# Order of transposes, transfers and weight splits at three places of a two-layer encoder kernel

**Trace summary.** How to read it: one execution, slowest core, us unless ns; L and a number is a source line. 1 busy time by engine, 2 the same in 40 slices (tenths; PEclk the granted TensorE clock), 3 DMA queues, 4 the chain that set the end, 5 groups by cost and what they waited for, 6 DMA issues and landing times.

```text
span 816.6 us, 11325 instructions
## 1 busy us (share of the span) xinstructions
PE 791.9 (97%) x4193; PEld 672.9 (82%) x4193; DVE 539.2 (66%) x747; ACT 408.9 (50%) x747; POOL 142.2 (17%) x212
## 2 busy tenths in 40 slices
PE   6998999999999999999989999999999999999997
PEld 5987888888778888888879778888877888888885
DVE  4878867566785665565567787676576755566564
ACT  5746534444474445444466574444336644444552
POOL 1885000001231111100115430000031201111110
PEclk9999999999999999999989999999999999999999
DMA  7747532334636555665328383332346465565531
GB/s 239 237 140 250 171 111 81 104 106 151 206 127 226 169 169 186 205 205 193 98 61 282 135 302 105 104 104 76 135 142 205 165 206 174 186 204 171 174 119 51
DMA packets 68461, 132.19 MB, mean 162 GB/s; under 512 B 2842, under 2 KB 10564, under 8 KB 68164
## 3 DMA queue, kind: packets, MB, share of 16 engines
q1 hardware_dynamic: 68276, 131.12, 47.9%
q10 hardware_dynamic: 144, 0.52, 0.2%
HBM read 130.59 MB, written 1.05 MB: 161 GB/s over the span
## 4 chain that ended last, share of the span: by engine, by line
PE 87%; DVE 8%; ACT 3%; DMA 1%; issue 1%; SPq 0%; POOLq 0%; POOL 0%; ACTq 0%; DVEq 0%
PE acc L1204 16%; PE acc L1206 16%; PE acc L1205 16%; PE tp L1459 6%; PE sc L1459 6%; PE acc L1312 5%; PE tp L1181 4%; PE acc L1238 4%; PE sc L1280 3%; DVE w_lo L873 3%; PE tp L1461 3%; PE sc L1461 3%; ACT s_both L619 1%; ACT w_hi L596 1%; DVE qT_a L937 1%; PE sc L1445 1%
## 5 line engine op out<-in xcount | busy, mean ns | idle before, releaser
L873 DVE TENSOR_TENSOR w_lo<-raw,w_hi 128x1024 fp32r<-128x1024 f32 (+3 forms) x256 | 308.0, 1223 | 156.9 <-ACT w_hi L596 155.5
L596 ACT CAST w_hi<-raw 128x1024 fp32r<-128x1024 f32 (+3 forms) x256 | 251.1, 995 | 187.5 <-PE acc L1206 117.8
L1204 PE MATMUL acc<-w_hi,s_both 128*128 128x512 f32 (+2 forms) x352 | 135.2, 384 | 1.4 <-DVE w_lo L873 1.0
L1204 PE MATMUL acc<-w_hi,s_hi 128*128 128x512 f32 (+1 forms) x328 | 128.2, 391 | 3.2 <-DVE w_lo L873 3.0
L1206 PE MATMUL acc<-w_hi,s_both 128*128 128x512 f32 (+2 forms) x352 | 131.2, 373 | 0.0
L1205 PE MATMUL acc<-w_lo,s_both 128*128 128x512 f32 (+2 forms) x352 | 131.2, 373 | 0.0
L1206 PE MATMUL acc<-w_hi,s_lo 128*128 128x512 f32 (+1 forms) x328 | 126.7, 386 | 0.0
L1205 PE MATMUL acc<-w_lo,s_hi 128*128 128x512 f32 (+1 forms) x328 | 126.5, 386 | 0.0
L484 POOL TENSOR_TENSOR tok<-k_b 128x512 f32<-128x512 f32 x32 | 37.0, 1160 | 266.5 <-ACT k_b L670 244.7
L1204 PEld LDWEIGHTS acc<-w_hi,s_both 128*128 128x128 f32 x352 | 66.3, 188 | 13.9 <-DVE w_lo L873 2.6
L1206 PEld LDWEIGHTS acc<-w_hi,s_both 128*128 128x128 f32 x352 | 66.2, 188 | 11.7
(11 more groups left out here) (169 smaller groups left out, 1107.3 us busy)
## 6 DMA issues: line engine op xcount, KB each, us to landing
raw<-in_w_mlp_in SPq DMA_DIRECT2D x32, 1024.0 KB, 5.4
raw<-in_w_mlp_out SPq DMA_DIRECT2D x32, 1024.0 KB, 5.0
raw<-in_w_in SPq DMA_DIRECT2D x24, 1024.0 KB, 5.4
raw<-in_w_oa SPq DMA_DIRECT2D x8, 1024.0 KB, 5.0
raw<-in_w_out SPq DMA_DIRECT2D x8, 1024.0 KB, 4.9
raw<-in_w_ob SPq DMA_DIRECT2D x4, 1024.0 KB, 5.0
raw<-in_w_in SPq DMA_DIRECT2D x4, 768.0 KB, 4.9
raw<-in_w_in SPq DMA_DIRECT2D x4, 576.0 KB, 6.3
```

The costliest lines, as they stand in the source:

```text
L596: s.copy(split_view(w_hi, p), raw_view(p)).then_inc(hi_ready, 1)
L873: v.tensor_tensor(split_view(w_lo, p), raw_view(p), split_view(w_hi, p).bitcast(F32), ALU.subtract)\
L1204: mm(banks[t][:, 0:N], h[:, kk, tk], wh[:, k, :], start=(start and k == 0), stop=False)
```

**Old kernel.**

| what | value |
|---|---|
| median of 3 runs | 817.43 us (817.23 to 818.51) |
| the profiled execution: its own time | 818.57 us |
| the profiled execution: span of the trace | 816.6 us |
| PE (matmul) busy | 791.9 us, 97% |
| DVE (VectorE) busy | 539.2 us, 66% |
| ACT (ScalarE) busy | 408.9 us, 50% |
| POOL (GpSimd) busy | 142.2 us, 17% |
| chain of work that ended last | PE 87%, DVE 8%, ACT 3%, DMA 1%, issue 1% |

**Computes.**

```python
u = rms_norm(x, g_mix_pre)
qa, ka, va, cq, ckv, ga, gb = jnp.split(u @ w_in, IN_OFFSETS, axis=-1)
qa, ka = apply_rope(qa, cos_a, sin_a), apply_rope(ka, cos_a, sin_a)
y_a = swa_sink_attention(qa, ka, va, sinks)              # 16 heads on 2 key heads, window of 2 chunks
qb = rms_norm(cq, q_norm) @ w_uq                         # its rope part is turned by the angle too
kv = rms_norm(ckv, kv_norm) @ w_ukv
y_b = mla_attention(qb, kb, vb)                          # 8 heads, causal over chunks of 64
mixed = sigmoid(ga + b_gate[0]) * (y_a @ w_oa) + sigmoid(gb + b_gate[1]) * (y_b @ w_ob)
x = x + rms_norm(mixed @ w_out, g_mix_post)
h = square(relu(rms_norm(x, g_mlp_pre) @ w_mlp_in)) @ w_mlp_out
x = x + rms_norm(h, g_mlp_post)
```

**Patch.** At the meeting of the two layers, TensorE turns `x` of tile 0 after the first k-block of the last piece rather than after that piece (`within_last`), and ScalarE and VectorE split the next layer's first two weight pieces and the turned `x` between the two halves of tile 1's sums. At the start, only the first gain vector, half of `x` of tile 0 and the first weight piece are transferred first; the other gains, the angles and the tables follow inside layer 0, and ScalarE loads the table of Exp first, then that of Sin, then that of Exp again. In both layers, the keys are turned before the first `uq` product and copied out by ScalarE, and the two halves of q are turned one product apart; VectorE splits a weight piece inside its rotation of q. In `first_product` the two lo·hi parts of tile 0 are moved apart.

```diff
-            sp.dma_start(pos_i[:, :], pos_d[0].rearrange("(t p) -> p t", p=P),
-                         allow_slow_non_contiguous=True).then_inc(pos_loaded, 16)
-            sp.dma_start(x[:, 0, :], x_d[0, 0:P, :]).then_inc(x_loaded[0], 16)
-            for src, (c, n) in zip((g_mix_pre, g_mlp_pre, q_norm, kv_norm), GAINS):
-                sp.dma_start(gain_rows[DEPTH * c:DEPTH * (c + n), :],
-                             src.rearrange("l (k p) -> (l k) p", p=P)).then_inc(gains_loaded, 16)
+            sp.dma_start(gain_rows[:, :], g_mix_pre.rearrange("l (k p) -> (l k) p", p=P)).then_inc(gains_loaded, 16)
+            sp.dma_start(x[:, 0, 0:COL], x_d[0, 0:P, 0:COL]).then_inc(x_half, 16)
+            for k0, k1 in (piece_rows(0), piece_rows(1)):
+                sp.dma_start(raw[:, 0, k0 * BQL:k1 * BQL].rearrange("p (k n) -> p k n", k=k1 - k0),
+                             w_in[0][k0 * P:k1 * P, C_CQ:C_CQ + BQL].rearrange("(k p) n -> p k n", p=P))\
+                    .then_inc(first_loaded if k0 == 0 else raw_full[0], 16)
+                if k0 == 0:
+                    sp.dma_start(x[:, 0, COL:D], x_d[0, 0:P, COL:D]).then_inc(x_loaded[0], 16)
...
-                        load(pos, n, w[h * COL:(h + 1) * COL, c0:c0 + N], wait=n != 6)
+                        if l > 0 or n > 0:
+                            load(pos, n, w[h * COL:(h + 1) * COL, c0:c0 + N], wait=n != 6)
...
+            def tables():
+                made = Steps(pool, table_step)
+                pool.wait_ge(sines, 2)
+                made.link(g.tensor_tensor(cost[:, :, :], turns[:, :, :], turns[:, :, :], ALU.mult))
+                made.link(g.tensor_scalar(cost[:, :, :], cost[:, :, :], -2.0, 1.0, ALU.mult, ALU.add))
+                g.tensor_scalar(sint[:, :, 0, :], sint[:, :, 1, :], -1.0, None, ALU.mult).then_inc(tables_ready, 1)
+                pool.wait_ge(tables_ready, 1)
...
+                if l == 0:
+
+                    pool.wait_ge(rstd_ready, 3 * TT)
+                    tables()
...
-            act.wait_ge(angles, 1)
-            s.activation(sint[:, :, 1, :], ang[:, :, :], ACT.Sin).then_inc(sines, 1)
-            s.activation(turns[:, :, :], ang[:, :, :], ACT.Sin, scale=0.5).then_inc(sines, 1)
-
-
-            act.wait_ge(x_loaded[0], 16)
+            act.wait_ge(freq_ready, 1)
+            s.activation(neg_m[:, 0:1], freq[:, 0:1], ACT.Exp).then_inc(warm, 1)
+            act.wait_ge(x_half, 16)
             act.dma_start(x[:, 1, :], x_d[0, P:2 * P, :]).then_inc(x_loaded[1], 16)
-
-
-            act.wait_ge(sines, 2)
-            s.activation(neg_m[:, 0:1], turns[:, 0, 0:1], ACT.Exp)
+            for src, (c, n) in list(zip((g_mix_pre, g_mlp_pre, q_norm, kv_norm), GAINS))[1:]:
+                act.dma_start(gain_rest[DEPTH * (c - KD):DEPTH * (c - KD + n), :],
+                              src.rearrange("l (k p) -> (l k) p", p=P)).then_inc(rest_loaded, 16)
+            act.dma_start(pos_i[:, :], pos_d[0].rearrange("(t p) -> p t", p=P),
+                          allow_slow_non_contiguous=True).then_inc(pos_loaded, 16)
+
+            def take_sines():
+                act.wait_ge(angles, 1)
+                s.activation(sint[:, :, 1, :], ang[:, :, :], ACT.Sin).then_inc(sines, 1)
+                s.activation(turns[:, :, :], ang[:, :, :], ACT.Sin, scale=0.5).then_inc(sines, 1)
+                act.wait_ge(sines, 2)
+                s.activation(neg_m[:, 0:1], turns[:, 0, 0:1], ACT.Exp)
...
-                state[0] = 0
-                act.wait_ge(gains_now, pos.count(1, 1))
-                turned_hi(pos, ("x", 0, 0))
-                hi(pos, 0)
+                if l == 0:
+                    act.wait_ge(gains_now, 1)
+                    turned_hi(pos, ("x", 0, 0))
+                    hi(pos, 0)
...
+                if l == 0:
+                    take_sines()
...
+                    if c == 0:
+                        hi(pos, 23)
+                        act.wait_ge(tp_full, pos.count(NF, FILL[("kA",)] + 1))
+                        b = bank(("kA",))
+                        for g in range(AKV):
+                            for t in range(TT):
+                                ins = s.copy(kT_a[0:AD, g, A_AT[t]], b[g * AD:(g + 1) * AD, A_KEYS[t]])
+                        ins.then_inc(k_turned, 1)
...
-                post_sums(pos, ("mlppost", 1), NP - 1)
+                state[0] = 0
+                if l + 1 < DEPTH:
+                    after = Pos(l + 1)
+                    hi(after, 0)
+
+                    def first_of_next():
+                        hi(after, 1)
+                        act.wait_ge(gains_now, after.count(1, 1))
+                        turned_hi(after, ("x", 0, 0))
+
+                    post_sums(pos, ("mlppost", 1), NP - 1, between=first_of_next)
+                else:
+                    post_sums(pos, ("mlppost", 1), NP - 1)
...
+            def take_rest():
+                made = Steps(dve, angle_step)
+                dve.wait_ge(rest_turned, 1)
+                for c, n in GAINS[1:]:
+                    ins = v.tensor_copy(gain_all[:, 0:DEPTH, c:c + n],
+                                        sc[1][:, DEPTH * (c - KD):DEPTH * (c - KD + n)]
+                                        .rearrange("p (l k) -> p l k", l=DEPTH))
+                made.link(ins)
+                v.tensor_copy(gain[:, KD:NGAIN], gain_all[:, 0, KD:NGAIN]).then_inc(rest_now, 1)
+
+                dve.wait_ge(pos_loaded, 16)
...
+                    if c == 1 and before is not None:
+                        before()
...
+                    if l == 0 and n0 == 1:
+                        dve.wait_ge(freq_ready, 1)
+                        take_rest()
...
-                    rope(v, steps, probs[:, 0, :], q_of_group(0, c).rearrange("p h (c d) -> p h c d", c=2), AG, AD // 2, 0, 1)\
-                        .then_inc(roped, 1)
+                    rope(v, steps, probs[:, 0, :], q_of_group(0, c).rearrange("p h (c d) -> p h c d", c=2), AG, AD // 2, 0, 1,
+                         between=lambda: lo(pos, p + 1)).then_inc(roped, 1)
                     dve.wait_ge(roped, pos.count(2, c + 1))
-                lo(pos, 25)
-                turned(pos, ("kA",))
+                lo(pos, 24)
+                dve.wait_ge(k_turned, pos.count(1, 1))
+                dve.sem_inc(tp_done, 1)
                 turned(pos, ("qA", 0, 0))
+                lo(pos, 26)
                 turned(pos, ("qA", 0, 1))
...
-                update_x(pos, ("mlppost", 1), 1)
+                state[0] = 0
+                if l + 1 < DEPTH:
+                    after = Pos(l + 1)
+
+                    def first_of_next():
+                        lo(after, 1)
+                        dve.wait_ge(gains_now, after.count(1, 1))
+                        turned(after, ("x", 0, 0))
+
+                    update_x(pos, ("mlppost", 1), 1, lambda: turned(after, ("x", 0, 1)), before=first_of_next)
+                else:
+                    update_x(pos, ("mlppost", 1), 1)
...
+                        if k == 1 and between is not None:
+                            between()
...
                 part(0, s1_hi, w_lo, range(2))
+                turned(pos, (kind, 0, 0))
+                part(0, s1_lo, w_hi, range(2))
                 part(0, s1_hi, w_hi, range(2, 4))
                 turned(pos, (kind, 0, 1))
-                part(0, s1_lo, w_hi, range(4))
+                part(0, s1_lo, w_hi, range(2, 4))
...
-                first_product(pos, 0, "x")
+                first_product(pos, 0, "x", turned0=l > 0)
+                if l == 0:
+                    turn_rest()
...
-                    if c == 2:
+                    if c == 0:
 
                         pe.wait_ge(pool_roped, pos.count(8, 2 * POOL_ROPED["kA"] + 2))
                         turn(pos, ("kA",), [kv_a[:, t, 0:AKV * AD] for t in range(TT)])
-                        pe.wait_ge(roped, pos.count(2, 2))
-                        extra(pos, ("qA", 0, 0))
-                        extra(pos, ("qA", 0, 1))
+                    elif c < 3:
+
+                        pe.wait_ge(roped, pos.count(2, c))
+                        extra(pos, ("qA", 0, c - 1))
                     for i in range(2):
                         product(pos, 20 + 2 * c + i, k0, s2, pair[1 - c % 2], i == 0, i == 1,
                                 free=projected(pos, before) if i == 0 else None)
-                turned(pos, ("qA", 0, 1))
+                turned(pos, ("qA", 0, 0))
                 pe.wait_ge(consts_ready, CONST_STEPS)
                 for i in range(NSTEP):
+                    if i == 2:
+                        turned(pos, ("qA", 0, 1))
...
+                                    between=within_last if t == 1 and i == 3 else None)
...
-                finish(pos, base + 8, 4, s2)
+                if l + 1 < DEPTH:
+                    finish(pos, base + 8, 4, s2, within_last=lambda: turn_x(Pos(l + 1), "x", 0))
+                else:
+                    finish(pos, base + 8, 4, s2)
```

(70 more changed lines are left out.)

**After the run.** New time over old: 0.9955, so close to no change.

| what | before | after |
|---|---|---|
| median of 5 runs | 818.1 us | 813.77 us (812.69 to 814.76) |
| ratio after to before, 95% interval | | 0.9955 (0.9944 to 0.9967) |
| the profiled execution: its own time | 818.57 us | 813.77 us |
| the profiled execution: span | 816.6 us | 812.0 us |

A forecast was written before the change was run, and what follows sets the result against it. TensorE, busy 97% of the span, was taken to bound the kernel. Layer boundary 4.5, uq and ukv 4 and start 1.5 us sum to 10 us, 817.4 - 10 = 807.4; predicted 808.0 us, range 804.0 to 813.0.

The forecast's parts named there:

- 4.5 us where the layers meet: Layer boundary: with x turned inside the last piece, 2 us of waiting and most of the clock come back, together 4.5 us.
- 4 us at the small products uq and ukv of both layers: At uq and ukv: waits of 1.64 and 0.78 us go, VectorE hands back some 0.4; 2 us per layer, 4 in all.
- 1.5 us at the start: Start: first weight lands near 6 instead of 8.40, but the second load still comes after the bytes before it; 1.5 us.
- the way to a slower kernel: Layer 0: angles and table loads, about 5 us, precede weight splits; clock still falls, later pieces wait; 820 us, slower 0.02.
- 2 us on the wait: Layer boundary: the first product follows the last piece at about 409.4 instead of 411.24; 2 us of waiting taken back.
- the rest of 4.5 us on the clock: Layer boundary: most of the clock's cost of 3.1 us comes back, since the pause before it goes.
- the 3.1 us that the prediction read from one trace: Behind the layer boundary: granted clock falls from 1.00 to 0.57 over 7.3 us, costing 0.43 x 7.3 = 3.1 us.
- a wait for a low part held up by the rotation: At uq and ukv: TensorE waits 1.64 us for a low part held up by VectorE's rotation; this wait goes.
- one for the copy of the keys: At uq and ukv: TensorE waits 0.78 us for the keys' copy; this wait goes.
- the 0.4 us that VectorE was to hand back: At uq and ukv: VectorE stays nearly full and hands back some 0.4 us, leaving 2 us per layer.

**Why the prediction was wrong.**

**What was forecast and what came.** The forecast was 808.0 us, from a sum of 10 us at three places: 4.5 us where the layers meet, 4 us at the small products uq and ukv of both layers, 1.5 us at the start. Measured were 813.77 us against 818.1, a gain of 4.3 us.

**The main cause.** The moved work stalls TensorE in layer 0 and costs 5.8 us. ScalarE runs its program in order, and the change puts the two sines in front of four weight pieces that TensorE needs next. There ScalarE waited 4.1 us for the angles, because VectorE made them late, ahead of other work of its own; TensorE then waited 4.2 us for the low part of a piece, and the granted clock was 0.81 and 0.76 of full speed in the two stretches of 4 us from 36 to 44 us, 1.7 us more. With the whole start put back as it was, and the other two places changed, the kernel took 807.61 us, 8.8 us below the kernel before and near the 8.5 us that the sum had for those two places: what the forecast lacked is in the main this stall. With only the angles made early again, and the sines left where the change had put them, TensorE's longest wait there was 0.3 us. So it is the wait in order for the angles that stalled it, and not the sines and table loads.

**The step that failed.** The sum had no term for the work moved out of the start; it cost 5.8 us. The prediction named it, as about 5 us of work that stands ahead of weight splits, but only as the way to a slower kernel, with a chance of 0.02, and there it asked that the clock should fall at the layers' meeting as well. In the sum, work off TensorE's path was taken to stay off it. At the start of the kernel before, VectorE made the angles in 2.1 us (3.03 to 5.09), before any weight had landed. In layer 0 the same operations took 4.3 us, from 29.63 to 33.92, with GpSimd at work beside them; made early again, with GpSimd idle, they took 2.1 us (3.42 to 5.49). One of them shows it, in the chain of waits of the kernel after:

```profile
31.31 1.74 DVE ang L920
```

GpSimd's timeline of the kernel after has beside it:

```profile
31.29 1.68 POOL L515 COPY qT_b<-qT_b 4x1792 f32<-4x1792 f32 x1
```

The two like it that followed took 0.24 us each. VectorE's operation ends 0.08 us after GpSimd's copy. The Trainium skill, "SBUF — State Buffer", section "SBUF: two separate sides", says that an operation of VectorE with two inputs in SBUF and one of GpSimd that reads SBUF exclude each other, and that the one which starts first keeps the port for its whole instruction. The trace agrees, by the 1.74 us against 0.24 us.

**Where the layers meet: right in the mechanism, the terms mis-sized.** The prediction said that the first product can follow the last piece, and that the clock is kept as the pause goes; it put 2 us on the wait and the rest of 4.5 us on the clock. In the profiled executions the place gave 4.9 us, and the granted clock in the 7.3 us behind it was 1.00 instead of 0.57. But that change alone moved the median by 3.4 us only (816.41 to 813.04). Eight executions of the kernel before were taken beside it. Those with a mean granted clock of 0.999 or 1.000 took 815.72 to 816.23 us, those with 0.995 or 0.996 took 817.06 to 817.67: a lower clock goes with some 1.3 us, not with the 3.1 us that the prediction read from one trace. The kernel with this change alone took 812.45 and 812.61 us where its mean clock was 0.999, some 3.5 us less than the former, without any such fall. So the waiting was worth more than 2 us. The timeline of the kernel before offers a reason: behind the first wait of 1.84 us stands a second one, which the sum left out:

```profile
412.92 1.01 PE L1238 MATMUL acc<-w_hi,s_both 128*128 128x384 f32 x2 [1.09 <-ACT w_hi L596]
```

That the sum of the two terms came near 4.9 us is in part luck.

**At uq and ukv: right in the mechanism, a little too small.** Forecast were 2 us per layer, from a wait for a low part held up by the rotation and one for the copy of the keys. Measured are 2.6 us in layer 0 and 2.4 us in layer 1 in the traces. With the old start it is 2.4 us in each, the two waits (1.64 and 0.78 us) in full: the 0.4 us that VectorE was to hand back did not show. By the times it is 5.4 us for both layers (813.04 with the layers' meeting alone, 807.61 with k and q reordered too).

**At the start: mis-sized, nothing gained.** 1.5 us were forecast. The products of k and v near 29 us began at 29.28 in the changed kernel, 0.2 us ahead of the kernel before; two kernels that kept the old start and had other parts of the change were there at 28.90 and 29.13. So no gain of the new start is shown. Two things stood in its way. ScalarE had been given five transfers to issue, the last until 7.43, so that the half of x that was turned by about 5 us was copied only from 7.53, and the first product began at 9.54, not earlier than the 9.37 of before. And an earlier first product did not bring on what follows by as much. With the angles made early and the other gains issued from SyncE's queue it began at 8.10, 1.4 us earlier, but tile 1 of x was turned only 0.6 us earlier than in the changed kernel (15.45 against 16.06). From 10.40 on TensorE waited for no weight there, and its products of 384 columns came 0.32 us apart, the pace of the lower clock level, until 14.2 us, and 0.17 us apart from then on; in the changed kernel the pace changed at 14.6 us.

**What is open.** With the new start and only the angles made early again, the kernel took 810.84 us, and the 2.4 us at uq and ukv in layer 0 are not gained. GpSimd comes to its rotations later there, and two splits of VectorE beside it take 2.37 us against 1.28 with the old start. Making the tables on VectorE besides brought 0.7 us of it back. Where the rest went was not settled. The kernel with the old start and the two other changes has the lowest median of all that were run, 807.61 us; the one with the tables on VectorE, at 809.49 us, is not clear of it.

**What to carry to other kernels.**

When work is moved from the start of a kernel into its body, price it where it lands: an engine that runs in order can put a wait, and not only its own busy time, ahead of what the bound engine needs next, and the work may run beside an engine that makes it slower. Ask of each moved operation what it waits for and which piece stands behind it. Here it was enough to make the angles early again; the sines that use them could stay. And before a fall of the clock is put into a sum, look whether other executions of the same kernel have it, and what their times are.

**What the runs showed of the hardware that was not expected.**

- A transfer's issue holds ScalarE: between 3.99 and 7.43 us it issued five, one of them for 1.62 us, and its copy of x came at 7.53 though x had been turned 2.4 us before (the turn began at 4.01 and took 1.12).
- VectorE's split of a 128x512 piece took 0.69 us while GpSimd stood idle. Where both were at work, which of the two was slowed differed: with the old start two such splits took 1.28 us, and GpSimd's product beside them 2.16 us instead of 0.74; with the new start and the angles made early the splits took 2.37 us, and GpSimd's products beside them 1.22 and 1.06.
- At the start TensorE's products of 384 columns came 0.32 us apart for some microseconds and then 0.17 us apart. The change came at 14.2 us in one kernel and at 15.4 us in another, and tile 1 of x was turned at 15.45 and 15.74: with such a spread, what an earlier transfer gained there is not to be told from one trace.
- A change of ScalarE's table cost the load alone: with the angles made early a split ended at 28.21, the load began at 28.23 and took 1.28 us, and the sine started at 29.53. The Trainium skill, "ScalarE: Activation LUTs", section "What ACT_TABLE_LOAD costs", gives 1283 ns for the load and some 1380 ns of draining besides. The load in the trace agrees, and the draining is not seen in it.
